# GpSimd takes the last head's two 1/rms values before it issues the next head's first four gathers

### What is the reference?

```python
def diff_core(q, k, v, q_pos, k_pos, lam):
    s = jnp.einsum('bqhcd,bkhcd->bhcqk', q, k).astype(F32) * (HEAD_DIM ** -0.5)
    mask = k_pos[None, :] <= q_pos[:, None]
    s = jnp.where(mask, s, -jnp.inf)
    p = jax.nn.softmax(s, axis=-1)
    a = p[:, :, 0] - lam * p[:, :, 1]
    return jnp.einsum('bhqk,bkhe->bqhe', a.astype(v.dtype), v)
...
def sample_attention(q, k, v, lam, *, pos, cache_k_l, cache_v_l, page_table):
    ...
    k_past = cache_k_l[page_table].reshape(DB, past, N_HEADS, 2, HEAD_DIM)
    v_past = cache_v_l[page_table].reshape(DB, past, N_HEADS, VDIM)
...
    o = attend(q, k, v, lam)
    attn_y = (rms_norm(o, p['subln_g']) * (1.0 - lam_init)).reshape(B, T, ATTN_W)
```

### What was edited?

GpSimd issues the first four gathers of keys of a layer's second, third and fourth head no longer at the end of the step `s = 7` of the head before, but at the beginning of the head itself, behind the two 1/rms values that the last head still owes (its last block's and the samples').

```diff
                         elif h:
                             rms(it - 1, QT_N - 1)
                             rms(it - 1, QT_N)
+                            for n in range(4):
+                                load(it, n)
                         if s == (1 if final else 0):
                             for n in range(4):
                                 k_product(it, n)
...
                         if s == 7 and not final:
                             split_lo(l, U_Q(h + 2))
-                            for n in range(4):
-                                load(it + 1, n)
```

### What does the profiler show before the change?

One profiled execution on the slowest core, in us unless ns is written; L12 is line 12 of the kernel. 1 busy time (PEld: TensorE's weight loads), 2 busy tenths in 40 slices (PEclk: granted clock), 3 DMA queues, 4 the chain that ended last, 5 costly groups with the idle time before them and its releaser, 6 DMA issues.

```text
span 2455.2 us, 39844 instructions
## 1 busy us (share of the span) xinstructions
PE 2393.9 (98%) x16278; PEld 2303.0 (94%) x16278; DVE 1264.3 (51%) x1732; ACT 721.0 (29%) x1366; POOL 814.4 (33%) x554
## 2 busy tenths in 40 slices
PE   7999989999999999999999999899999999999998
PEld 7988879999999999999998888798999999999998
DVE  7766664564344434444575666537444443444345
ACT  5244442422211111222333444425212122112122
POOL 2177754222222222212233667622221222222221
PEclk9999999999999999999999999999999999999999
DMA  4365653211111111111123656430111111111111
GB/s 161 108 197 181 195 180 108 73 44 52 43 45 49 46 49 43 43 43 52 65 74 132 191 165 216 160 98 27 61 48 38 52 52 43 50 44 51 43 43 70
DMA packets 78746, 210.86 MB, mean 86 GB/s; under 512 B 8923, under 2 KB 30195, under 8 KB 78369
## 3 DMA queue, kind: packets, MB, share of 16 engines
q1 hardware_dynamic: 58000, 141.03, 17.8%
q0 software_dynamic: 18496, 67.58, 8.3%
q10 hardware_dynamic: 2144, 0.79, 0.2%
HBM read 181.35 MB, written 20.01 MB: 82 GB/s over the span
## 4 chain that ended last, share of the span: by engine, by line
PE 80%; POOL 6%; DVE 6%; issue 5%; ACT 2%; DMA 1%; SPq 0%; POOLq 0%; DVEq 0%; ACTq 0%
PE bank L931 37%; PE bank L952 18%; PE bank L570 7%; PE bank L585 5%; POOL arena L1388 2%; PE bank L1002 2%; POOL arena L1380 2%; POOL w_lo L1342 1%; PE bank L644 1%; DVE parts_b L2239 1%; PE bank L977 1%; PE bank L669 1%; DVE act_lo L2033 1%; PE bank L748 1%; DVE arena L2043 1%
## 5 line engine op out<-in xcount | busy, mean ns | idle before, releaser
L1467 POOL TENSOR_TENSOR w_lo<-w_raw,w_hi 128x1024 fp32r<-128x1024 f32 x120 | 311.2, 2601 | 1043.3 <-ACT w_hi L1841 1043.3
L931 PE MATMUL bank<-act_hi,w_hi 128*128 128x344 f32 x1968 | 422.1, 323 | 1.4 <-POOL w_lo L1467 1.4
L931 PE MATMUL bank<-act_hi,w_lo 128*128 128x344 f32 x1968 | 417.0, 320 | 0.0
L931 PE MATMUL bank<-act_lo,w_hi 128*128 128x344 f32 x1968 | 415.4, 319 | 0.0
L931 PEld LDWEIGHTS bank<-act_hi,w_hi 128*128 128x128 f32 x1968 | 328.8, 188 | 5.5 <-POOL w_lo L1467 2.1
L931 PEld LDWEIGHTS bank<-act_hi,w_lo 128*128 128x128 f32 x1968 | 332.5, 189 | 0.0
L931 PEld LDWEIGHTS bank<-act_lo,w_hi 128*128 128x128 f32 x1968 | 328.2, 188 | 0.0
L1841 ACT ACTIVATE w_hi<-w_raw 128x1024 fp32r<-128x1024 f32 x126 | 131.3, 1059 | 596.3 <-PE bank L931 273.7
L2440 DVE TENSOR_TENSOR resid<-bank,resid 128x1032 f32<-128x1032 f32 x160 | 197.1, 1232 | 200.8 <-PE bank L952 200.8
L570 PE MATMUL bank<-act_hi,w_hi 128*128 128x344 f32 x672 | 224.1, 333 | 0.2 <-ACT arena L1689 0.2
L570 PE MATMUL bank<-act_hi,w_lo 128*128 128x344 f32 x672 | 221.9, 330 | 0.0
(11 more groups left out here) (266 smaller groups left out, 4485.1 us busy)
## 6 DMA issues: line engine op xcount, KB each, us to landing
w_raw<-in_w_up SPq DMA_DIRECT2D x88, 512.0 KB, 3.5
w_raw<-in_w_down SPq DMA_DIRECT2D x44, 512.0 KB, 3.5
w_raw<-in_w_in SPq DMA_DIRECT2D x32, 512.0 KB, 4.4
out<-arena SPq DMA_DIRECT2D x22, 512.0 KB, 3.5
arena<-arena SPq DMA_DIRECT2D x64, 129.0 KB, 2.4
w_raw<-in_w_out SPq DMA_DIRECT2D x16, 448.0 KB, 5.0
mix_spill<-arena SPq DMA_DIRECT2D x12, 516.0 KB, 3.4
arena<-in_x_prompt SPq DMA_DIRECT2D x8, 512.0 KB, 10.3
```

The source lines that it names most:

```text
L931: ins = pe.matmul(grp(u[0])[:, t, :], w_of(w, l, n, k), x[:, k, cols(t)], start=(k == 0 and n_ == 0), stop=(k == KC - 1 and n_ == 2))
L1467: pool.tensor_tensor(w_lo[:, slot, :], w_raw[:, r % SLOTS, 0:1024], w_hi[:, slot, :].bitcast(F32), ALU.subtract).then_inc(w_lo_done, 1)
```

### How fast was the old version?

| | before |
|---|---|
| median of 3 runs | 2455.41 us (2454.09 to 2455.85) |
| the profiled execution | 2456.99 us, span 2455.2 us |
| TensorE (PE) busy | 2393.9 us (98%) |
| VectorE (DVE) busy | 1264.3 us (51%) |
| ScalarE (ACT) busy | 721.0 us (29%) |
| GpSimd (POOL) busy | 814.4 us (33%) |
| chain that ended last | PE 80%, POOL 6%, DVE 6%, issue 5% |

### What did the forecast say?

TensorE, busy nearly all of a head, and GpSimd, without slack at a middle head's beginning, were taken as the bound. Four middle heads +13 us and last heads -3 us gave +10 us: 2465 us, range 2451 to 2473.

### What happened to the run time?

Change in run time: +0.67%.

The changed kernel takes 2471.43 us (median of 6 runs, 2469.39 to 2475.92) against 2454.75 us before (6 runs): ratio 1.0067, 95% interval 1.0055 to 1.0078. It is 16.7 us slower. The profiled executions show 15.0 us: spans of 2455.2 and 2470.2 us.

What follows compares the result with a forecast made beforehand.

Steps and rivals of the forecast that it cites:

- What bounds a middle head: At a middle head's beginning GpSimd has no slack: four gathers, two 1/rms pairs, four key products of about 2.35 us each.
- The size of the shift: Middle heads: first gather, products and next 1/rms some 4.2 us later; charged 3.3 us per head because TensorE has fill matmuls.
- the 7.1 us of before: Middle head's beginning before the change: time from first gather's start (262.71) to first key product's start (269.84).
- the other outcome that the forecast named: TensorE's fill absorbs the product delay; 2.2 us earlier 1/rms counts at six head beginnings: 13 us less, 2442 us; faster 0.15.
- Forecast for the four heads +13 us: Two middle heads in each layer, four in all, charged 3.3 us each for GpSimd's later products and 1/rms.
- TensorE waits for the new head's first 1/rms: Middle head's beginning: VectorE, then TensorE's transpose of that row block, wait for this 1/rms directly behind four key products.
- The last heads, -3 us: Each layer's last head: gathers' delay hidden behind the first 1/rms, earlier 1/rms feeds TensorE; about -1.5 us each.

### Why was the prediction right in time and wrong in one of its terms?

The prediction was 2465 us (2451 to 2473), slower; the kernel took 2471.43 us against 2454.75 us.

*What bounds a middle head: right.* It said that GpSimd has no slack at the beginning of a middle head, so that gathers issued behind the last head's two 1/rms values push the key products and the 1/rms values behind them back, and that TensorE waits for these at its transposes of output blocks. In the second head TensorE's wait at these transposes rose from 0.7 to 4.2 us, and the head from 70.55 to 74.22 us; over the four middle heads this wait grew by 10.3 us, and the heads by 11.0 us. With the change made in the middle heads alone the kernel took 2466.94 us, 1.0040 of before. This is the larger part of the main cause: before, GpSimd waited 4.72 us and then issued the four gathers while ScalarE made the square that the last 1/rms needs; now it waits 7.38 us, for that square, and issues the gathers behind it, so its products and everything behind them come 2.1 to 2.5 us later.

*The size of the shift: wrong, and offset.* It charged 4.2 us of delay to the products and let TensorE's fill matmuls absorb 0.9 of it. The gathers did leave 4.4 us later, but their pages then landed in at most 4.8 us where the forecast kept the 7.1 us of before, so the products came only 2.1 to 2.5 us later. And nothing of that was absorbed: the second head lost 3.67 us, which is its 2.5 us plus a wait of 1.1 us for a later page, the other three 2.3 to 2.5 us. So the other outcome that the forecast named, a delay wholly absorbed and 2.2 us gained at all six head beginnings, did not come, although the last head's 1/rms did start 2.1 us earlier (for the second head, 9.75 in place of 11.87 us behind GpSimd's weight split at the end of the first). Forecast for the four heads +13 us, measured +11.0 us. That these are near each other is in part luck: the delay was taken too long, and the absorption that was taken off it was not there.

*TensorE waits for the new head's first 1/rms: too narrow.* The forecast named this one value. With that 1/rms taken ahead of the fourth product in the middle heads the kernel took 2484.60 us, 13 us more than the changed kernel: the first wait of 1.6 us went, and the wait for the third block became 3.91 us. What TensorE waits for is the end of GpSimd's late stretch of products, gathers and page landings, as far as this run shows, not its first 1/rms alone.

*The last heads, -3 us: the step that failed.* It said that in a layer's last head the gathers' delay is hidden and the earlier 1/rms feeds TensorE, 1.5 us less each. Each took 3.4 us more. The earlier 1/rms did shorten TensorE's wait at the transposes, from 1.9 and 2.1 us to 1.0 us in each, and the products were indeed not what TensorE waited for. But the forecast looked only for those who wait for the gathers, and put the other transfers that now share the time with them at nothing. Four gathers of 512 KB each, some 2 MB, moved into the time in which the last head's value store and then the reload of the mixer's last chunk run. That store landed in 7.2 us in place of 3.9 in the first layer, the reload took 7.50 and 7.10 us in place of 5.18 and 5.29, and behind the longer wait TensorE's granted clock was 0.50, 1.2 GHz, and the next eleven matmuls of the first layer lasted 4.06 us in place of 2.19. With the change made in the last heads alone the kernel took 2462.74 us, 1.0027 of before. With the changed order but gathers of a quarter of the bytes the reload took 4.41 and 4.61 us and the last heads 64.84 and 65.66 us, below the 66.64 and 66.38 us of before; the same small gathers in the old order changed nothing (2456.15 us, ratio 1.0001). So the bytes, at this time, are the cause. With this term 9.8 us off (+6.8 for -3), that the measured time still lies in the range, 1.6 us below its upper end, is luck too. The Trainium skill, "DMA: Bandwidth & Descriptors", section "Queues, rings and completion order", says that each DMA engine goes round the queue rows that have work, a packet at a time; the trace agrees as far as it goes, gathers on the software queue (issued from 343.78 to 348.53 us, landing in 5.8 us, median) and the store and reload on the hardware queue (issued at 347.98 and 349.00 us) being under way at once, but no run shows the order of packets.

*The main cause in one sentence:* gathers that had been issued in GpSimd's idle time, while TensorE and ScalarE finished the last head, were put behind the end of that work; this made GpSimd late in four middle heads (11.0 us) and laid 2 MB of transfers over a reload on the path in two last heads (6.8 us).

What stays open: how a middle head's loss splits between GpSimd's own lateness and the later landing of its fifth to eighth pages. A run with one weight split moved out of the late stretch removed the wait of 2.12 us for the third block in the trace, put 1.0 us of it at the fourth, delayed other copies by some 15 us and took 2512.42 us.

### What carries over to other kernels?

Before an asynchronous issue is moved behind a value that somebody waits for, look at what the issuing engine does in the meantime: here the four issues filled a wait of the engine where they stood, and cost 11 us over four heads where they were put. Then list the transfers that the moved one will run beside, not only its own consumers; a reload on the path, 516 KB, took some 2 us longer although nothing of its own order had changed. And taking one value of a late engine ahead of its other work moved the wait, here, to the next value from it.

### What was not expected of the hardware?

One long wait cost more than two short ones. In the changed kernel TensorE waits 1.60 and 2.12 us in a middle head, and the granted clock stays at 1.00; with the first of these removed the other became 3.91 us and the clock fell to 0.50 in the following microseconds, where twelve fill matmuls took 2.69 us on the chain of waits, as against 1.90 us for twelve at full clock in the chain of the kernel before. At the reload in the last head, the 1.60 us wait of the kernel before left the clock at 1.00, and the 3.61 us of the kernel after did not. The length of a wait is not all: at the beginning of the last head before, where TensorE waits 1.56 us and is busy for 1.19 us between 338.53 and 341.53 us, the clock was 0.50 from 341.53 to 344.53 us.

A gather's landing may depend on its company, which no run here takes apart: in the second head the product came 6.7 us behind the first gather's issue in the old order (192.17 to 198.83 us), where a weight load was issued at 192.29 us; in the new order the gather was issued 4.3 us behind that load (191.94 and 196.24 us) and its product began 4.8 us later, as soon as GpSimd was free.
